# A decoder step: first output weight split during the mixing, head selectors kept, weight slots exchanged

**Trace summary.** One profiled execution on the slowest core, in us unless ns is written; L12 is line 12 of the kernel. 1 busy time (PEld: TensorE's weight loads), 2 busy tenths in 40 slices (PEclk: granted clock), 3 DMA queues, 4 the chain that ended last, 5 costly groups with the idle time before them and its releaser, 6 DMA issues. The chain is left out here.

```text
span 1908.1 us, 39408 instructions
## 1 busy us (share of the span) xinstructions
PE 1761.3 (92%) x17315; PEld 1581.6 (83%) x17315; DVE 968.0 (51%) x1733; ACT 477.4 (25%) x917; POOL 261.1 (14%) x351
## 2 busy tenths in 40 slices
PE   5999997997988778888879999999999999999997
PEld 5999994565666537888539999999999999999997
DVE  6333315775677575444353365455455445445446
ACT  6122213553222252222153321111111111111113
POOL 1000003233776120000112200000000000000000
PEclk8999999997899858999669999999999999999998
DMA  8211103110766300000141011110110110110112
GB/s 243 58 45 45 42 12 111 28 41 21 228 220 219 99 1 3 4 4 4 32 159 56 23 45 33 55 47 28 53 53 28 50 56 28 50 56 29 50 34 109
DMA packets 134980, 119.27 MB, mean 63 GB/s; under 512 B 16675, under 2 KB 121496, under 8 KB 134539
## 3 DMA queue, kind: packets, MB, share of 16 engines
q1 hardware_dynamic: 122875, 78.06, 13.8%
q0 software_dynamic: 11792, 38.17, 6.3%
q10 hardware_dynamic: 144, 0.52, 0.1%
HBM read 102.94 MB, written 11.44 MB: 60 GB/s over the span
## 5 line engine op out<-in xcount | busy, mean ns | idle before, releaser
L205 PE MATMUL bank<-normed2T_hi,w_hi 128*128 128x384 f32 (+1 forms) x1032 | 337.3, 327 | 0.0
L207 PE MATMUL bank<-normed2T_lo,w_hi 128*128 128x384 f32 (+1 forms) x1032 | 336.9, 326 | 0.0
L206 PE MATMUL bank<-normed2T_hi,w_lo 128*128 128x384 f32 (+1 forms) x1032 | 336.9, 326 | 0.0
L205 PEld LDWEIGHTS bank<-normed2T_hi,w_hi 128*128 128x128 f32 x1032 | 193.8, 188 | 1.6 <-issue 1.6
L207 PEld LDWEIGHTS bank<-normed2T_lo,w_hi 128*128 128x128 f32 x1032 | 193.8, 188 | 0.0
L206 PEld LDWEIGHTS bank<-normed2T_hi,w_lo 128*128 128x128 f32 x1032 | 193.8, 188 | 0.0
L494 DVE TENSOR_TENSOR w_lo<-work,w_hi 128x1024 fp32r<-128x1024 f32 (+1 forms) x112 | 115.3, 1030 | 129.5 <-ACT w_hi L489 129.5
L205 PE MATMUL bank<-inner_hi,w_hi 128*128 128x384 f32 (+1 forms) x480 | 157.9, 329 | 5.8 <-DVE w_lo L494 5.8
L205 PE MATMUL bank<-normedT_hi,w_hi 128*128 128x384 f32 (+3 forms) x480 | 158.0, 329 | 5.6 <-DVE w_lo L494 5.6
L206 PE MATMUL bank<-normedT_hi,w_lo 128*128 128x384 f32 (+3 forms) x480 | 157.8, 329 | 0.0
L207 PE MATMUL bank<-normedT_lo,w_hi 128*128 128x384 f32 (+3 forms) x480 | 157.7, 329 | 0.0
(11 more groups left out here) (439 smaller groups left out, 3224.7 us busy)
## 6 DMA issues: line engine op xcount, KB each, us to landing
work<-in_w_up_dram SPq DMA_DIRECT2D x44, 512.0 KB, 3.9
work<-in_w_down_dram SPq DMA_DIRECT2D x40, 256.0 KB, 2.8
work<-in_w_in_dram SPq DMA_DIRECT2D x19, 512.0 KB, 3.9
residualT<-residual_spill SPq DMA_DIRECT2D x1, 4352.0 KB, 16.1
work<-in_x_prompt_dram SPq DMA_DIRECT2D x8, 512.0 KB, 5.5
residual_spill<-rwkv_streamsT SPq DMA_DIRECT2D x8, 512.0 KB, 4.2
work<-in_w_out_dram SPq DMA_DIRECT2D x8, 512.0 KB, 4.2
out_dram<-rwkv_streamsT SPq DMA_DIRECT2D x8, 512.0 KB, 2.6
```

Of the source, the lines that this page charges most:

```text
L205: pe.matmul(out, w[0], x[0], start=first, stop=False)
L206: pe.matmul(out, w[1], x[0], start=False, stop=False)
L207: return pe.matmul(out, w[0], x[1], start=False, stop=last)
```

**Old kernel.**

| | us |
|---|---|
| median of three runs (lowest, highest) | 1910.68 (1907.53, 1913.37) |
| the profiled execution's own time | 1910.18 |
| span of that execution's records | 1908.1 |
| PE busy in the span | 1761.3 (92%) |
| DVE busy | 968.0 (51%) |
| ACT busy | 477.4 (25%) |
| POOL busy | 261.1 (14%) |
| PE's first product of the mixing stage starts | 952.27 |
| PE's first product of the output projection starts | 992.62 |
| granted TensorE clock, mean over the span | 0.947 |

**Task.**

```python
# rwkv7_mix, after the recurrence: y has shape (B, T, heads=6, 64)
mu = jnp.mean(y, axis=-1, keepdims=True)
var = jnp.mean(jnp.square(y - mu), axis=-1, keepdims=True)
y = ((y - mu) * lax.rsqrt(var + GN_EPS)).reshape(Bn, T, A_WIDTH) * p['lnx_w'] + p['lnx_b']
bonus = (jnp.sum(rh * kh * p['r_k'], axis=-1, keepdims=True) * vh).reshape(Bn, T, A_WIDTH)
out = (y + bonus) * g
# decoder_layer
x = x + jnp.concatenate([ya, yb, yc], axis=-1) @ p['w_out']      # 1024 x 1024
yf, conv_new = conv_ffn(rmsnorm(x, p['g_ffn']), conv_prev, p)    # 1024 -> 5632, 2816 -> 1024
x = x + yf
```

**Change tried.** The mixing stage no longer loads `heads_in`; the copy that the operands stage loaded stays in the weight ring, at words 768 to 1248 (the buffers of the operands stage are moved to make room, so that all that stays lies in the ring's first half). The loads of the first two tiles of `w_out` are issued first in the mixing stage, ahead of the nine stores of states. ScalarE casts tile 0 between the last square and the square root of the variances, VectorE subtracts between the last centring and the reciprocal. The two slots are exchanged from here on, so that tile 0 goes to the ring's second half. The next stage's ScalarE and VectorE programs lose the split of tile 0 at their heads.

```diff
-        prod, di = wring[:, 768:768 + TPAD], wring[:, 768 + TPAD:768 + 2 * TPAD]
+        prod, di = wring[:, 1248:1248 + TPAD], wring[:, 1248 + TPAD:1248 + 2 * TPAD]
...
-        heads_in = wring[:, 768 + 2 * TPAD:768 + 2 * TPAD + 480].rearrange("p (m c) -> p m c", m=3)
-        norms = wring[:, 768 + 2 * TPAD + 480:768 + 2 * TPAD + 864]
+        heads_in = wring[:, 768:1248].rearrange("p (m c) -> p m c", m=3)
+        norms = wring[:, 1248 + 2 * TPAD:1248 + 2 * TPAD + 384]
...
-        heads_in = cw.take(480).rearrange("p (m c) -> p m c", m=3)
...
+        wsp = wsp[::-1]
         with nc.Block() as block:
             @block.sync
             def _(sp):
-                sp.dma_start(heads_in, I["c_heads"]).then_inc(s_hd, 16)
-
+                for m in range(2):
+                    sp.dma_start(w_out_raw[m], w_out[:, :, m * P:(m + 1) * P]).then_inc(s_w[m], 16)
                 for b in range(NB):
...
-                for m in range(2):
-                    sp.dma_start(w_out_raw[m], w_out[:, :, m * P:(m + 1) * P]).then_inc(s_w[m], 16)
                 sp.dma_start(xT, spill).then_inc(s_xr, 16)
...
-                pe.wait_ge(s_hd, 16)
                 for m, c in jobs:
...
+                act.wait_ge(s_w[0], 16)
+                split_hi(0, (KD, P), w_out_raw[0], ow_hi, ow_hi, 0)
                 act.wait_ge(y_var, NJ)
                 nc.scalar.activation(devs[0:96], PS[1][0:96, 0:384], ACT.Sqrt, ...
...
+                split_lo(0, (KD, P), w_out_raw[0], ow_hi, ow_lo)
                 dve.wait_ge(y_root, 1)
                 dve.reciprocal(devs[0:96], devs[0:96]).then_inc(y_ri, 1)
...
-        wl = [split_pair(f"down_last{i}", RW + (LAST + i) % 2 * 2 * KD * P, ...
+        wl = [split_pair(f"down_last{i}", RW + (LAST + i + 1) % 2 * 2 * KD * P, ...
...
-                out_hi(act, 0)
                 for c, k in parts:
...
-                split_lo(0, (KD, P), w_out_raw[0], ow_hi, ow_lo)
                 for j, (c, k) in enumerate(parts):
```

More of the change, by code:

```diff
@@ L2341, in build @@
         assert cw.at <= KD * T + 2 * T
-        s_xr, s_hd = sem("residual_back"), sem("head_sums_in2")
+        s_xr = sem("residual_back")
+        ow_hi, ow_lo = nc.alloc_semaphore("w_out_hi"), nc.alloc_semaphore("w_out_lo")
+        wsp = wsp[::-1]
         with nc.Block() as block:
@@ L2488, in build @@
         xn2 = split_pair("normed2T", RA, RS, KD * T, KD)
-        ow_hi, ow_lo, x_hi, x_lo = sem("w_out_hi"), sem("w_out_lo"), sem("mixed_hi"), sem("mixed_lo")
+        x_hi, x_lo = sem("mixed_hi"), sem("mixed_lo")
         inv_rms = sqb[:, 0:384]
@@ L2552, in build @@
         halves_k = GROUPS[-1]
-        wl = [split_pair(f"down_last{i}", RW + (LAST + i) % 2 * 2 * KD * P, RW + ((LAST + i) % 2 * 2 + 1) * KD * P,
+        wl = [split_pair(f"down_last{i}", RW + (LAST + i + 1) % 2 * 2 * KD * P, RW + ((LAST + i + 1) % 2 * 2 + 1) * KD * P,
                          KD * P, halves_k) for i in range(2)]
```

**Estimate beforehand.** TensorE was taken not to bound the kernel where the change acts, as it waits at two stage heads. Gains of 2.7 and 1.8 us sum to 4.5; 1910.7 less 4.5 is 1906.2, forecast as 1906.0 us, range 1902.5 to 1909.5.

**After the run.** New time over old: 0.9972, so close to no change.

| | before | after |
|---|---|---|
| median of 20 runs, us | 1909.16 (1905.68 to 1914.24) | 1904.17 (1896.51 to 1912.33) |
| the profiled execution's own time, us | 1910.18 | 1896.51 |
| its span, us | 1908.1 | 1894.4 |
| mean granted TensorE clock over the span | 0.947 | 0.955 |

The ratio of the times is 0.9972, with a 95% interval of 0.9962 to 0.9983: 5.3 us faster (3.2 to 7.3). The profiled execution was the fastest of the 20, so the difference of the two spans, 13.7 us, is not the change's worth; it has to be split up by place. Over 20 runs the time before is 1.5 us lower than the 1910.68 known from three.

The account below looks back on a forecast made before the run.

Parts of the forecast that it names:

- First gain: Head of the mixing stage: with the table already on chip, the sums start at about 949.6, not 952.27: 2.7 us.
- Second gain: Head of the output stage: without the weight's split, the first product comes after about 1.1 us, not 2.9: 1.8 us.
- What is added has room.: Mixing stage: cast (1.05 us) and subtraction (1.23) fit into idle gaps of 1.95 us on ScalarE and 4.42 on VectorE.
- TensorE's clock can move it by some 2 us either way.: At the 18 sums (4.00 us) and first output product (0.66): with shorter gaps before them the clock may rise earlier.
- No loss elsewhere: Moved stores and exchanged slots cost nothing on the path; what is gained before the first output product should reach the end.
- output products that might stay longer at the lower level: Strongest way to no gain: work in the gaps shifts clock rises and root; sums and output products give back over 5 us.

**Why the prediction was right, and which step missed.**

The forecast was 1906.0 us, range 1902.5 to 1909.5, most likely within 0.3%. Measured were 1904.17 us and 5.3 us less than before (3.2 to 7.3), which is 0.28%. The main cause is that TensorE no longer waits at the head of the mixing for the table of head selectors: 2.6 us of wait are gone. With the table kept alone the kernel was 4.2 us faster (1.3 to 6.9), with the split of the output weight moved alone 0.2 (between 3.2 faster and 2.9 slower). The sums behind that wait also ran at TensorE's upper clock in both traces of the changed kernel, in 2.14 us instead of 4.00; how much of that is the change's doing is said below. The steps add up to 4.5 us, taken off a time of 1910.7 that came out as 1909.16 over 20 runs. Two things that this sum left out pull in opposite directions (a loss of up to 1.0 us and a gain of up to 1.9), so that the number came as near as it did is in part luck.

- **First gain, 2.7 us by starting the sums with the stage.** Right: they start 0.05 us after the stage's first work, before 2.68. That is 2.63 us.
- **Second gain, 1.8 us by taking the weight's split off the head of the output stage.** Right, a little less: the first product starts 1.27 us after its stage's first work, before 2.93, which gives 1.66. All four kernels with the split moved show 1.27, all three without it 2.93 or 2.94. The short cast took 0.52 us where 0.45 was estimated.
- **"What is added has room."** This step missed: it held only at one clock. The gap of 1.95 us ahead of the root is time in which ScalarE waited for TensorE, and it was read from a trace with TensorE at the lower level. Where TensorE runs at 2.4 GHz there, the variances come sooner and the gap closes: in the first trace of the changed kernel the root starts 1.09 us after the last variance products, against 0.10 before. The added cast costs 1.0 us there. In its second trace TensorE was slower, and the cast fitted. Put behind the root, cast and subtraction held nothing up, and that kernel was as fast, 5.0 us below before (2.7 to 7.3); the 1.0 us was not seen in the times. The loads of the weight were issued 12.2 us ahead of the cast and not 15, and the cast did not wait for them.
- **"TensorE's clock can move it by some 2 us either way."** The size is right for the sums, but the clock was left out of the sum, and for the reason given, that shorter gaps may let it rise earlier, the traces are no proof. In the four traces without a wait at the head of the mixing the 18 sums take 2.14 us, in the three in which TensorE waits 2.0 to 2.9 us there 4.00 to 4.06: a difference of 1.86. But in all four the upper clock had been granted 0.7 to 2.0 us before the stage began, where the change does nothing. Of the three with a wait, one (the split moved alone) had the upper clock too and lost it in the wait; in the other two, the kernel before among them, it had not risen. So early sums are worth 1.86 us more in an execution in which the clock has risen; in one in which it has not, nine products put at the very start of the stage took 4.06 us, and this gain is not there.
- **No loss elsewhere, and output products that might stay longer at the lower level.** From the first output product to the end it was 915.42 us, before 915.48. The output products did stay longer at the lower level, until 984.9, 5.9 us behind the first (before 4.4 us, until 997.0), but no loss is left at the end.

The corrected sum, an estimate from these traces, is 2.63 + 1.66 = 4.29 us, less 0 to 1.0 for the cast ahead of the root: 3.3 to 4.3 where the clock has not risen by the start of the mixing. Where it has, 1.86 us come on top: 5.2 to 6.2. Measured were 5.3 (3.2 to 7.3), and 5.2 (1.1 to 9.2) when the changed kernel was timed once more. These intervals hold both sums, so the times don't show how much of the clock's 1.86 us counts on average.

The two profiles alone would mislead: their spans differ by 13.7 us. Of these 5.0 lie ahead of the mixing stage, 3.8 of them already at the first products of line 1386 (493.7 against 489.9), which the change doesn't touch; and 2.4 of the 6.9 us in the mixing stage are a shorter stretch at the lower clock behind the sums, 2.0 of which were gone when the changed kernel was profiled again. The start of the mixing stage wandered between 941.99 and 959.66 in eight traces. The clock is only part of the reason. Between the changed kernel and the one with the split behind the root this start differs by 15.1 us, and 4.6 of these lie in the recurrence, which ran at the upper level in both (first the changed kernel, then the other; columns: the stretch, its length, busy time of PE, PEld, DVE, ACT and POOL, granted clock, DMA share, GB/s):

```profile
729.80:906.80 177.00, 159.20 (x5192) 150.37 (x5184) 82.65 (x189) 47.08 (x106) 13.86 (x11) 1.00 0.04 8
```

```profile
741.40:923.00 181.60, 160.36 (x5192) 150.73 (x5184) 82.69 (x189) 47.06 (x106) 13.97 (x12) 1.00 0.04 8
```

What the idle time does to the clock is shown in one trace directly: with the split moved alone the upper clock was there when TensorE began to wait, and gone 1.1 us before the sums started (0.50 from 958.20 on, sums from 959.32). The Trainium skill, "TensorE: Matmul & The Clock Gate", Part 1, says that the gate's level follows how busy TensorE has been recently, and that idle time closes it. With that the trace agrees. It is not the whole story: with the wait filled by nine products of no use, these ran at the lower clock for 4.06 us, and only the sums behind them in 2.23.

When the clock rises around the end of the recurrence differs from execution to execution: from 2.0 us ahead of the mixing stage to 14.3 us into it. The Trainium skill, "TensorE: Matmul & The Clock Gate", Part 1, says that how many products of one kernel run at the lower clock varies from run to run. With that these eight traces agree.

That the four kernels with early sums had the upper clock in their traces, and only one of the other four, may be chance; the traces are too few to tell. The moved buffers of the operands stage show no cost there: from that stage's load of the table to the first product of the recurrence it was 72.6 and 74.0 us in the two traces without the move, and 71.9 to 74.1 in the six with it. No run moved these buffers alone, so an effect on what follows stays open.

**What to carry to other kernels.**

A short wait of TensorE at the head of a stage can have two prices: its length (here 2.6 us), and what the products behind it lose if the clock falls meanwhile (1.9 us, in one trace). Before crediting the clock to a change, look whether its level differed already ahead of the first instruction that the change touches. A gap on a helper engine that waits for TensorE is room only at the clock of that trace: put added work behind the step that the path waits for, not ahead of it. And where chance can move the span of one execution by more than the change does, split the difference of two profiles by stage before crediting any of it to the change.

**What the runs showed of the hardware that was not expected.**

- TensorE can be busy and stay at 1.2 GHz. Nine products of no use put ahead of the sums, back to back, took 4.06 us, and behind the end of the recurrence the clock of the kernel before was at 0.50 in a stretch in which TensorE was busy all of it:

```profile
940.00:944.00 4.00, 4.00 (x12) 0.50 0.00 0
944.00:948.00 4.00, 4.00 (x19) 0.50 0.00 0
```

- The same instructions meet the rise of the clock at very different times. The lower level began 24 to 30 us ahead of the mixing stage in all eight traces, and lasted from 24 us (the second trace of the changed kernel) to 44 us (the kernel with the sums held by a wait, 921.7 to 966.0).

- A cast between an activation of one table set and a root of another made no second table load: 1.28 us once, ahead of the root, with the cast on either side of it. The Trainium skill, "ScalarE: Activation LUTs", Table sets, says that cheap functions such as a copy stand in every set. With that both traces agree.
